# Expert weight matrices as neighbouring rows to a partition, with gate and up products reading columns in pairs

## The edit

The loads of gate, up and down put rows `KD*q` to `KD*q+7` (for down `KF*q` to `KF*q+3`) on partition q, which is 16 KB of neighbouring DRAM for each partition. Before, partition q held rows q, q+128, q+256 and so on, each a run of 2 KB (gate, up) or 4 KB (down). The contraction index of every product is permuted to match. The normalised rows are written with their channels in the new order, the router weights are loaded in it, and each half of the gate and up products takes two of every four weight columns, so that the down product finds its rows.

```diff
             def expert_weights(l, e, p, which):
                 s = 3 * p + which
-                src = (w_gate, w_up, w_down)[which]
-                dst = (slot8, slot8, slot4)[which][s]
-                src = src[bass.ds(l, 1), bass.ds(e, 1)].rearrange("a b (k q) n -> q (a b k) n", q=P)
-                sp.dma_start(dst, src).then_inc(w_arr[s], 16)
+                src = (w_gate, w_up, w_down)[which][bass.ds(l, 1), bass.ds(e, 1)]
+                sp.dma_start(slots[s], src.rearrange("a b (q k) n -> q (a b k n)", q=P)).then_inc(w_arr[s], 16)
...
                 pl.dma_start(wr[:, :, 0:NG], w_router_group[bass.ds(l, 1)].rearrange(
-                    "a (k q) n -> q (a k) n", q=P)).then_inc(gain2_in, 16)
+                    "a (q k) n -> q (a k) n", q=P)).then_inc(gain2_in, 16)
                 pl.dma_start(wr[:, :, NG:NG + NE], w_router_expert[bass.ds(l, 1)].rearrange(
-                    "a (k q) n -> q (a k) n", q=P)).then_inc(gain2_in, 16)
+                    "a (q k) n -> q (a k) n", q=P)).then_inc(gain2_in, 16)
...
                             for k in range(KD):
                                 for h in range(2):
-                                    o = k * F + h * (F // 2)
+                                    cols = gate_up[p][:, :, k * F:(k + 1) * F].rearrange(
+                                        "p m (q c) -> p m q c", c=KF)[:, :, :, 2 * h:2 * h + 2]
                                     ins = pe.matmul(bank[2][BLK * h:BLK * (h + 1), :], xTe[:, k % 4, k // 4, :],
-                                                    gate_up[p][:, :, o:o + F // 2],
-                                                    start=(k == 0), stop=(k == KD - 1), skip_group_check=True)
+                                                    cols, start=(k == 0), stop=(k == KD - 1), skip_group_check=True)
...
                             for j in range(2):
-                                ins = pe.transpose(bank[3][:, j * P:(j + 1) * P], act_g[:, j * P:(j + 1) * P],
-                                                   C("ident"))
+                                ins = pe.transpose(bank[3][:, j * P:(j + 1) * P],
+                                                   act_g.rearrange("p (q c) -> p q c", c=2)[:, :, j], C("ident"))
...
-                    dv.scalar_tensor_tensor(out=hn[:, t, :], in0=X[:, t, :], scalar=rstd[:, t:t + 1],
-                                            in1=gains[:, which, :], op0=ALU.mult, op1=ALU.mult)\
+                    rows, x_in_t, gain = hn[:, t, :], X[:, t, :], gains[:, which, :]
+                    if which == 1:
+                        rows = rows.rearrange("p (k q) -> p k q", q=P)
+                        x_in_t, gain = (v.rearrange("p (q k) -> p k q", q=P) for v in (x_in_t, gain))
+                    dv.scalar_tensor_tensor(out=rows, in0=x_in_t, scalar=rstd[:, t:t + 1],
+                                            in1=gain, op0=ALU.mult, op1=ALU.mult)\
                         .then_inc(hn_done, 1)
```

## The computation

```python
def hier_moe(x, norm_g, w_rg, w_re, w_gate, w_up, w_down):
    h = rms_norm(x, norm_g).reshape(t, d)
    g_prob = softmax(h @ w_rg)                      # [1024, 4]
    e_logits = (h @ w_re)                           # [1024, 32]
    # top group, two experts of its eight, weights normalised
    ...
    def expert_block(args):
        xblk, e = args
        return (silu(xblk @ w_gate[e]) * (xblk @ w_up[e])) @ w_down[e]
    # w_gate, w_up: [2, 32, 1024, 512]; w_down: [2, 32, 512, 1024]
    y = segment_sum(yb * buf_w[:, None], buf_tok, num_segments=t)
    return x + y
```

## Where the time went without the edit

| what | value |
|---|---|
| time, median of three runs | 2434.32 us |
| the profiled execution, span | 2433.5 us |
| TensorE matmul busy | 2171.8 us (89%) |
| TensorE weight loads busy | 1269.3 us (52%) |
| VectorE busy | 899.2 us (37%) |
| ScalarE busy | 697.3 us (29%) |
| DMA over the span | 547.66 MB, 225 GB/s |
| DMA packets | 264013 |
| q1, the queue of the weights | 497.06 MB in 221856 packets |
| L873, gate and up products | 236.7 + 226.2 us busy |
| mean granted TensorE clock | 0.955 |

### Its profile

How to read it: one execution, slowest core, us unless ns; L and a number is a source line. 1 busy time by engine, 2 the same in 40 slices (tenths; PEclk the granted TensorE clock), 3 DMA queues, 4 the chain that set the end, 5 groups by cost and what they waited for, 6 DMA issues and landing times.

```text
span 2433.5 us, 31574 instructions
## 1 busy us (share of the span) xinstructions
PE 2171.8 (89%) x10294; PEld 1269.3 (52%) x10295; DVE 899.2 (37%) x1744; ACT 697.3 (29%) x1189; POOL 232.0 (10%) x227
## 2 busy tenths in 40 slices
PE   5989999999799898989479899899997998989893
PEld 4767667788533333333156676677885333333331
DVE  4775464435411111111248654744454111111112
ACT  4336543232211111111134365432322111111110
POOL 2050031000000000000101400410000000000001
PEclk9989999999899999999779899999998999999997
DMA  9522011135399999999811221121353999999995
GB/s 292 219 70 70 35 70 70 70 112 178 137 381 391 390 390 393 390 390 393 289 44 70 70 70 38 67 72 67 139 180 130 390 391 393 390 392 392 390 391 196
DMA packets 264013, 547.66 MB, mean 225 GB/s; under 512 B 43936, under 2 KB 46176, under 8 KB 263760
## 3 DMA queue, kind: packets, MB, share of 16 engines
q1 hardware_dynamic: 221856, 497.06, 55.0%
q0 software_dynamic: 41824, 49.32, 6.4%
q10 hardware_dynamic: 240, 0.09, 0.0%
HBM read 511.87 MB, written 36.44 MB: 225 GB/s over the span
## 4 chain that ended last, share of the span: by engine, by line
PE 78%; DVE 10%; issue 6%; ACT 4%; DMA 2%; POOL 0%; DVEq 0%; ACTq 0%; POOLq 0%
PE bank L800 31%; PE bank L873 19%; PE bank L843 10%; PE bank L890 9%; PE bank L852 2%; ACT hT L1077 2%; PE bank L701 2%; DVE ring_r L1152 2%; DVE S L1246 2%; PE bank L712 1%; DVE rr L1142 1%; PE bank L668 1%; PE bank L682 1%; DVE rr L1273 1%; DVE small L1242 1%
## 5 line engine op out<-in xcount | busy, mean ns | idle before, releaser
L800 PE MATMUL bank<-hT_r,ring_r 128*128 128x512 f32 x1632 | 549.7, 411 | 13.8 <-DVE ring_r L1152 7.7
L800 PEld LDWEIGHTS bank<-hT_r,ring_r 128*128 128x128 f32 x1632 | 320.4, 196 | 100.8 <-DVE ring_r L1152 20.3
L800 PE MATMUL bank<-X_r,ring_r 128*128 128x512 f32 x816 | 328.9, 403 | 0.0
L873 PE MATMUL bank<-ring,hT 128*64 128x512 f32 x1024 | 236.7, 616 | 37.1 <-issue 35.2
L1375 DVE TENSOR_TENSOR hT<-hT,bank 128x256 f32<-128x256 f32 x64 | 26.9, 421 | 644.6 <-ACT hT L1086 644.6
L1152 DVE TENSOR_TENSOR ring_r<-ring,ring_r 128x1024 fp32r<-128x1024 f32 x166 | 204.2, 1236 | 144.7 <-ACT ring_r L948 137.7
L843 PE MATMUL bank<-hn,PT 128*64 128x512 f32 x1056 | 242.9, 600 | 7.9 <-DVE PT L1350 7.9
L873 PE MATMUL bank<-mix,hT 128*64 128x512 f32 x1024 | 226.2, 594 | 20.6 <-issue 20.6
L948 ACT ACTIVATE ring_r<-ring 128x1024 fp32r<-128x1024 f32 x166 | 173.0, 1052 | 58.3 <-PE bank L800 35.1
L873 PEld LDWEIGHTS bank<-ring,hT 128*64 128x64 f32 x1024 | 84.0, 142 | 187.2 <-issue 187.2
L800 PEld LDWEIGHTS bank<-X_r,ring_r 128*128 128x128 f32 x816 | 160.4, 197 | 35.5 <-issue 3.6
(11 more groups left out here) (195 smaller groups left out, 2506.2 us busy)
## 6 DMA issues: line engine op xcount, KB each, us to landing
mix<-in_w_up SPq DMA_DIRECT2D x32, 2048.0 KB, 22.8
mix<-in_w_gate SPq DMA_DIRECT2D x32, 2048.0 KB, 18.8
ring<-in_w_up SPq DMA_DIRECT2D x32, 2048.0 KB, 22.5
ring<-in_w_gate SPq DMA_DIRECT2D x32, 2048.0 KB, 18.6
ring<-in_w_down SPq DMA_DIRECT2D x32, 2048.0 KB, 19.9
mix<-in_w_down SPq DMA_DIRECT2D x32, 2048.0 KB, 20.2
ring<-in_w_in SPq DMA_DIRECT2D x28, 2048.0 KB, 8.3
results_by_slot<-hT POOLq DMA_DIRECT2D x64, 256.0 KB, 12.3
```

The lines of the kernel that those rows point to most:

```text
L800: ins = pe.matmul(ps[:, :], stationary, moving, start=first and j == 0, stop=last and j == 2)
L873: ins = pe.matmul(bank[2][BLK * h:BLK * (h + 1), :], xTe[:, k % 4, k // 4, :], gate_up[p][:, :, o:o + F // 2], start=(k == 0), stop=(k == ...
```

## Measured

The kernel now needs 7.1% more time.

The changed kernel took 2605.37 us, the median of four runs (2602.9 to 2609.45), against 2434.49 us before (four runs). The ratio is 1.071, with a 95% interval of 1.0691 to 1.0728: 7% slower.

The account below looks back on a forecast made before the run. The prediction took the weight loads' DMA rate to bound the two expert loops, 16.8 us an expert. Faster loads save 30 us and normalisations add 2: 2434 - 30 + 2 = 2406 us, range 2378 to 2465 us.

Parts of the forecast that it names:

- the one on the stores: DMA rate in the expert loops: dips at result stores to about 350 GB/s stay; between them 393 to 414.
- the forecast 16.3: Expert loops: DMA settles at 412 to 418 GB/s, so an expert goes from 16.8 to about 16.3 us.
- TensorE needs 15.24 us a block: First expert loop: TensorE's time for a block whose weights already lay there; 32 blocks are 488 us.
- the loads set the pace at 16.8 us an expert: First expert loop: queue q1 needs 16.8 us an expert; 30 experts loaded inside make 504 us, plus the last block.
- the other 38 us of a loop: First expert loop, 525.5 us: what TensorE's 488 us leave, claimed as short waits at L873 for weights.
- the forecast 28 us: Whole kernel: net gain from 30 us saved by faster loads and 2 us added by normalisations, 2434 to 2406 us.
- up to 1 us a block of it is hidden: Gate and up products, L873: TensorE waits a little in every block, so up to 1 us more would be hidden.
- The forecast's strongest way to slower: L873 reading pairs 16 bytes apart: a quarter more time gives about 2465 us, twice about 2800; chance one in four.
- the eight normalisations with a stride of 32 bytes cost 1 us a layer: Eight normalisations of 1.28 us, now strided: most overlap the output projection, 1 us a layer is on the path.

## Afterwards

### Why the prediction was wrong

The forecast was 2406 us (range 2378 to 2465, faster at 0.56); the kernel took 2605.37 us, ratio 1.071 (1.0691 to 1.0728).

The main cause is the length of the runs, through the result stores. With the loads in 16 KB runs, the 16 DMA engines moved about nine of them for each 4 KB packet of a result store (253 runs, 4.15 MB, beside 28 such packets in 10 us). A store is 64 such packets: it took 17.5 us to land in the median and 23 to 28 in the busy stretches, where the median had been 12.3. The arithmetic of a block takes 15.6 us. ScalarE must wait for the store before it copies the next result into the single buffer: 746 us in all, against 83 before. TensorE stood idle behind it, its granted clock fell to 0.50, the lower level of 1.2 GHz, in the lulls (739 to 744 us), and a down product that takes 3.6 us at full clock took 5.7. With the 16 KB runs put alone into the kernel before, it took 2625.41 us; with the new layout but runs of 2 and 4 KB, 2445.32 us; with the change and a second result buffer, 2423.31 us.

The step that failed is the one on the stores. The prediction read the dips in the DMA rate, from about 400 down to 350 GB/s at every result store, and said that these dips "stay". It treated the store as a fixed cost to the loads and never asked what longer loads would do to the store. The numbers to ask with were there: 12.3 us for a store of 256 KB, one buffer, 16.8 us for an expert. With the 1.35 us from the start of ScalarE's copy to the store's issue that leaves about 3 us before the wait for the store sets the pace, and the loads' packets were to become four to eight times as long. In the changed kernel the store used up more than that, and an expert came round every 19.6 us between 700 and 1100 us (128.11 MB of loads, at 6.29 MB an expert) in place of the forecast 16.3.

This is also where the Trainium skill bears. Its page "DMA: Bandwidth & Descriptors", section "Queues, rings and completion order", says that each DMA engine goes round the queues it has work for by whole packets and takes about 9 to 17 descriptors from one before it turns to the next. No run shows the turns themselves, so whether one run is one descriptor is open. What the traces show is how many packets of the loads passed for one data packet of a store: 22 runs of 2 KB in the kernel before (356 beside 16 in 2 us), 13 of 4 KB when all runs were cut to that (187 beside 14), nine of 16 KB in the changed kernel, and six where each load was cut in halves of 64 partitions (126 beside 20). If a run counts as a descriptor, two of these four lie in the page's range. The time between two store packets on one engine, which is what the store feels, was 2 us at 22 runs and 5.7 us at nine.

Point by point, on the rest:

- That TensorE needs 15.24 us a block, that the loads set the pace at 16.8 us an expert, and that the other 38 us of a loop are waits at the gate and up products: the pace is right for the kernel before; the waits there come to 57.7 us over both loops (37.1 and 20.6 in its profile), 29 a loop and not 38. In the changed kernel neither sets the pace; the store does.
- That 16 KB runs raise the DMA rate so that an expert takes 16.3 us: the size was right wherever the store didn't set the pace: with two result buffers the loads took 16.1 us an expert, and with 4 KB runs and one buffer 16.3. Of the forecast 28 us these two kernels won 11 (2423.31 us) and 15 (2419.24 us, one run). The changed kernel itself won nothing of it.
- That reading weight columns in pairs may be slower, and that up to 1 us a block of it is hidden: the read costs little: the gate and up products take 7.2 us at full clock instead of 6.87, about 5% more, and a block 15.57 instead of 15.24. The page "SBUF — State Buffer", section "Door 1: The DMA port swizzle", says in the Trainium skill that reads run at full rate with two hits or more to a 16-byte line; pairs of float32 are two, and the trace shows nearly but not wholly that, with the 7.2 us. The forecast's strongest way to slower, this read, was the wrong one.
- That the eight normalisations with a stride of 32 bytes cost 1 us a layer: VectorE took 2.08 to 2.23 us for each of the four in the first layer, instead of 1.28. With the new layout and runs of 2 and 4 KB the first loop began 6.2 us later than before (667.42 against 661.21 us). In the changed kernel it was 8.6 us, but 2.7 of them were there when the first of these normalisations started (618.04 against 615.32 us). Part of the rest is that the router's last products slipped past 640 us, where the granted clock had fallen in both kernels (0.54 and 0.50 from 640 to 642 us, 0.50 after that); one group of them took 3.64 us instead of 1.99. The stretch between the loops, with the second layer's normalisation, didn't grow (685.2 against 686.2 us). So the term was too small for the first layer. Layout and strides with the old runs cost 0.46% in all (2445.32 us, 11 us).

### What to carry to other kernels

Before a load is made of longer runs, list what else shares the DMA engines with it and what waits for that: here a small store slowed from 12.3 us behind runs of 2 and 4 KB to 17.5 us in the median, and 23 to 28 us in busy stretches, behind runs of 16 KB, and a single buffer turned this into a wait of every engine. Take runs as long as the rate needs and no longer; here 4 KB gave 403 GB/s against 391 with the old mix and 406 with 16 KB, and left the store at 14.4 us, which is just what one block of 15.6 us can hide. If long runs are wanted, give the small transfer a second buffer first (2423.31 us against 2605.37), and look into the trace for how many packets it is cut into.

### What the runs showed of the hardware that was not expected

- Beside 16 KB runs the store's pace went by data packets and not by bytes: 28 packets of 4 KB or 31 of 2 KB in 10 us. With no load beside it, it went by bytes: about 11 packets of 4 KB or 23 of 2 KB in one us, 45 to 50 GB/s in both cases. On ScalarE's hardware queue, where the same 256 KB went out as 128 packets instead of 64, the kernel was slower still, 2793.19 us; that the number of packets is the reason is argued, not shown.
- With each load as two transfers of 64 partitions the DMA moved 210 GB/s, where it had moved above 400 beside a store with transfers of 128, and the kernel took 3332.03 us. The Trainium skill has this in "SBUF — State Buffer", section "Can I just issue two DMAs to hit both halves?": the ports that a transfer reaches follow from its own partitions, and two transfers don't add up. The rate of half agrees with it.
- Cutting the same load by rows (two transfers of all 128 partitions) cost no rate: 391 GB/s with 2 and 4 KB runs, as before.
